# Who copies the queries, when the output projection's operand is made, and when GpSimd masks its blocks

## The edit

Three things. In half 1 VectorE copies the queries by residue, with a semaphore of its own, and ScalarE the keys only. The delta rule's half of `hb` is made before the last merge, and the output projection waits for each half of the operand at the weight section that first uses it (0 and 2 of 4); half 1's job is a tick shorter. GpSimd starts its first two masked blocks when VectorE's first T is written, and not when A is.

```diff
@@ mixer_ticks
         t.append(("att", u, 0))
+        if h == 0 and u == UNITS:
+            t.append(("conv", 0, 0))
...
     if h:
-        t += [("idle", 0, 0)] * 3 + [("merge", 3, 0), ("merge", 3, 1), ("idle", 0, 0), ("merge", 3, 2), ("merge", 3, 3)]
-    t += [("conv", k, 0) for k in range(2)]
+        t += [("conv", 0, 0)] + [("idle", 0, 0)] * 2
+        t += [("merge", 3, 0), ("merge", 3, 1), ("idle", 0, 0), ("merge", 3, 2), ("merge", 3, 3)]
+    t += [("conv", 1, 0)]
@@ GpSimd, chunk
-                            pool.wait_ge(delta["A_ready"], n + 1)
+                            pool.wait_ge(delta["T_first"], n + 1)
                             block_of_a(0)
                             block_of_a(1)
@@ TensorE, rgroup
+                    if mix0 is not None and j in (0, 2):
+                        pe.wait_ge(delta["mix_lo"], mix0 + 1 + j // 2)
@@ TensorE, qk
-                            pe.wait_ge(attn["k_class"], 2 * hd + 2)
+                            pe.wait_ge(attn["k_class"], hd + 1)
+                            pe.wait_ge(attn["q_class"], hd + 1)
@@ TensorE, the stream (half 0; half 1 likewise with 4 and mix0=2)
-            pe.wait_ge(delta["mix_lo"], 2)
             job[0] = norm(1, 4)
             for _ in range(2):
-                rgroup(hb, 4, TT, 2)
+                rgroup(hb, 4, TT, 2, mix0=0)
@@ ScalarE
-                        if h and u >= 0 and u % 4 < 2 and u // 4 + 1 < AH:
-                            by_residue(u // 4 + 1, u % 4 == 0)
-                    elif what == "load" and h and l >= 6:
-                        by_residue(0, l == 6)
+                        if h and u >= 0 and u % 4 == 0 and u // 4 + 1 < AH:
+                            keys_by_residue(u // 4 + 1)
+                    elif what == "load" and h and l == 6:
+                        keys_by_residue(0)
...
-                            act.wait_ge(attn["outT_psum"], 12 if h else 4)
+                            act.wait_ge(attn["out_psum"], (h + 1) * UNITS)
@@ VectorE
+                def queries_by_residue(hd):
+
+                    dve.wait_ge(attn["qk_in0"] if hd % 2 == 0 else attn["qk_in1"], 96 * (AH // 2 + hd // 2 + 1))
+                    if hd >= 2:
+                        dve.wait_ge(attn["scores"], UNITS + 4 * (hd - 1))
+                    dve.tensor_copy(q_class(hd), q_asis[:, hd % 2, :, :].bitcast(F32).rearrange("p b (c r) -> p b r c", r=TT)).then_inc(attn["q_class"], 1)
...
+                        if h and u >= 0 and u % 4 == 1 and u // 4 + 1 < AH:
+                            queries_by_residue(u // 4 + 1)
+                    elif what == "load" and h and l == 7:
+                        queries_by_residue(0)
```

More of the change, by code:

```diff
@@ L386, in hybrid_layer @@
             "neg_max", "probs", "pT_psum", "pT_sbuf", "out_psum", "out_sbuf", "outT_psum", "outT_sbuf",
-            "k_class", "stat_out", "stat_in", "merge_diff", "merge_exp", "out_merged", "outT_sum")}
+            "k_class", "q_class", "stat_out", "stat_in", "merge_diff", "merge_exp", "out_merged", "outT_sum")}
         memo = {n: sem("m_" + n) for n in (
@@ L1072, in cgran, with rgroup @@
                         tick()
-            def rgroup(op, n, tiles, subs, act0=None):
+            def rgroup(op, n, tiles, subs, act0=None, mix0=None):
                 xh, xl = op
@@ L1493, in _ @@
             finish()
-            pe.wait_ge(delta["mix_lo"], 4)
             for _ in range(2):
-                rgroup(hb, 4, TT, 2)
+                rgroup(hb, 4, TT, 2, mix0=2)
             job[0] = norm(4, 7)
@@ L1795, in chunk, with keys_by_residue @@
                         act.activation(arena[:, VNEW, :], SB[1][:], ACT.Copy).then_inc(delta["vnew_sbuf"], 1)
-                def by_residue(hd, keys):
+                def keys_by_residue(hd):
                     act.wait_ge(attn["qk_in0"] if hd % 2 == 0 else attn["qk_in1"], 96 * (AH // 2 + hd // 2 + 1))
@@ L1801, in by_residue @@
                         act.wait_ge(attn["scores"], UNITS + 4 * (hd - 1))
[L1802 to L1806, removed]
+                    act.activation(k_class(hd), strided(flat(k_asis[:, hd % 2, :, :])).bitcast(F32), ACT.Copy).then_inc(attn["k_class"], 1)
                 def exp(u):
```

## What the kernel has to compute

```python
x = x + 0.5 * post(swiglu(pre(x)))                   # width 2816
h = pre(x)
qa, ka, va, za, aa, ba, qb, kb, vb = split(h @ w_in)
o_a = gdn_mixer(qa, ka, va, za, aa, ba)              # group A: gated delta rule, 4 heads x 128
o_b = dilated_mixer(qb, kb, vb)                      # group B: 8 heads x 64, branches (128,1), (512,4), (2048,16)
x = x + post(concat(o_a, o_b) @ w_out)
x = x + post(cross_attention(pre(x), norm(mem)))     # 4 heads, 256 memory tokens
x = x + 0.5 * post(swiglu(pre(x)))
```

## Baseline

| | us |
|---|---|
| time, median of 3 runs (2454.43 to 2455.96) | 2454.53 |
| profiled execution | 2454.38 |
| its span, first to last instruction | 2452.7 |
| TensorE busy (99%) | 2419.0 |
| VectorE busy (51%) | 1239.4 |
| ScalarE busy (39%) | 962.9 |
| GpSimd busy (18%) | 442.5 |
| chain that ended last: TensorE's share | 96% |
| ScalarE's copy of queries by residue (L1805), one of 8 | 2.04 |
| ScalarE's copy of keys by residue (L1803), one of 8, mean | 2.03 |
| VectorE's split of a weight tile, 128x1024 (L2051), mean | 1.235 |
| VectorE's masking multiply of A, 128x512 (L2345), mean | 0.692 |

### Its profile

The page is one execution under the profiler, slowest core; times in us unless marked ns, Lnnn a source line. Parts: engine busy times, 40 slices in busy tenths (PEclk is TensorE's granted clock), DMA queues, the critical chain, the costliest instruction groups (busy, mean ns, idle before and its releaser), DMA issues.

```text
span 2452.7 us, 31975 instructions
## 1 busy us (share of the span) xinstructions
PE 2419.0 (99%) x12800; PEld 2005.9 (82%) x12800; DVE 1239.4 (51%) x2012; ACT 962.9 (39%) x1503; POOL 442.5 (18%) x605
## 2 busy tenths in 40 slices
PE   8999999999999999999999999999999999999997
PEld 7888888888888888888888877888788888888886
DVE  6353334673555534468845475445453536433334
ACT  6332223432333224645434343487253434322222
POOL 1442000201222221122112242332020012100001
PEclk9999999999999999999999999999999999999998
DMA  7644333535322235344344341664343244533331
GB/s 218 195 153 130 95 95 98 161 92 166 95 61 69 70 103 145 114 166 127 87 119 140 93 127 60 166 144 103 123 130 110 86 146 163 172 95 103 95 95 69
DMA packets 333522, 293.04 MB, mean 119 GB/s; under 512 B 14528, under 2 KB 272832, under 8 KB 332864
## 3 DMA queue, kind: packets, MB, share of 16 engines
q1 hardware_dynamic: 297856, 204.56, 28.1%
q0 software_dynamic: 34336, 86.18, 11.6%
q10 hardware_dynamic: 1184, 0.27, 0.1%
HBM read 257.34 MB, written 33.62 MB: 119 GB/s over the span
## 4 chain that ended last, share of the span: by engine, by line
PE 96%; DVE 1%; ACT 1%; issue 1%; POOL 0%; DMA 0%; SPq 0%; DVEq 0%; ACTq 0%; POOLq 0%
PE acc L1066 18%; PE acc L1068 18%; PE acc L1067 18%; PE acc L1092 10%; PE acc L1094 10%; PE acc L1093 10%; PE side L1332 2%; PE side L1147 1%; PE side L1390 1%; PE side L1256 1%; PE side L1313 1%; PE side L1227 1%; PE side L1239 1%; PE side L1293 0%; PE side L1160 0%
## 5 line engine op out<-in xcount | busy, mean ns | idle before, releaser
L2051 DVE TENSOR_TENSOR w_lo<-w_raw,w_hi 128x1024 fp32r<-128x1024 f32 x384 | 474.1, 1235 | 526.1 <-ACT w_hi L1569 524.3
L1569 ACT ACTIVATE w_hi<-w_raw 128x1024 fp32r<-128x1024 f32 x384 | 405.8, 1057 | 557.4 <-PE acc L1094 314.6
L1066 PE MATMUL acc<-ha_hi,w_hi 128*128 128x512 f32 (+1 forms) x960 | 380.8, 397 | 0.0
L1066 PE MATMUL acc<-hb_hi,w_hi 128*128 128x512 f32 x960 | 373.6, 389 | 0.0
L1068 PE MATMUL acc<-hb_hi,w_lo 128*128 128x512 f32 x960 | 373.5, 389 | 0.0
L1067 PE MATMUL acc<-hb_lo,w_hi 128*128 128x512 f32 x960 | 373.4, 389 | 0.0
L1068 PE MATMUL acc<-ha_hi,w_lo 128*128 128x512 f32 (+1 forms) x960 | 368.6, 384 | 0.0
L1067 PE MATMUL acc<-ha_lo,w_hi 128*128 128x512 f32 (+1 forms) x960 | 367.7, 383 | 0.0
L1092 PE MATMUL acc<-w_hi,act_hi 128*128 128x512 f32 x688 | 273.8, 398 | 0.0
L1094 PE MATMUL acc<-w_lo,act_hi 128*128 128x512 f32 x688 | 268.4, 390 | 0.0
L1093 PE MATMUL acc<-w_hi,act_lo 128*128 128x512 f32 x688 | 268.1, 390 | 0.0
(11 more groups left out here) (405 smaller groups left out, 3378.3 us busy)
## 6 DMA issues: line engine op xcount, KB each, us to landing
w_raw<-in_ffn_w_gate SPq DMA_DIRECT2D x88, 512.0 KB, 3.7
w_raw<-in_ffn_w_up SPq DMA_DIRECT2D x88, 512.0 KB, 3.7
w_raw<-in_ffn_w_down SPq DMA_DIRECT2D x88, 512.0 KB, 3.4
w_raw<-in_w_in SPq DMA_DIRECT2D x56, 512.0 KB, 3.8
x_dram<-xbuf POOLq DMA_DIRECT2D x24, 512.0 KB, 3.0
xbuf<-x_dram POOLq DMA_DIRECT2D x24, 512.0 KB, 6.2
w_raw<-in_w_out SPq DMA_DIRECT2D x16, 512.0 KB, 3.5
w_raw<-in_mem_wq SPq DMA_DIRECT2D x16, 512.0 KB, 4.0
```

What stands on the lines that cost most here:

```text
L1066: pe.matmul(out, hi[:, k, 0:m], xh[:, k, 0:n], start=(k == 0), stop=False)
L1569: act.activation(w_hi[:, j % RING, :], w_raw[:, j % RING, :], ACT.Copy).then_inc(w_hi_ok, 1)
L2051: dve.tensor_tensor(w_lo[:, j % RING, :], w_raw[:, j % RING, :], w_hi[:, j % RING, :].bitcast(F32), ALU.subtract).then_inc(w_lo_ok, 1)
```

## Timing with the edit

Change in run time: -0.24%.

The changed kernel takes 2449.15 us (median of 11 runs, 2448.71 to 2450.97); the kernel before took 2454.53 us beside it (11 runs, 2452.74 to 2456.76). The ratio is 0.9976, 95% interval 0.9968 to 0.9984: faster, by 5.4 us between the medians. The profiled execution took 2449.53 us, its span 2447.8 us (before: 2454.38 and 2452.7).

What follows compares the result with a forecast made beforehand. TensorE was taken to bound the kernel, busy 2419.0 of 2452.7 us. Operand and clock 3.9 us, GpSimd's blocks 2.2 us and queries 0 sum to 6.1 us off, so 2448.4 us, range 2445.0 to 2452.0.

Steps and rivals of the forecast that it cites:

- GpSimd's blocks behind T: Half 1's delta-rule chunks: with GpSimd's masked blocks started after VectorE's first T, T leaves about 1 us earlier; 2.2 of 3.1 us counted.
- The expected payback: Same chunks: part of the 3.1 us returns because GpSimd's blocks now collide with the next VectorE operations; 2.2 us stay counted.
- all of 3.9 us back: Output projection, end of half 1: operand's first half ready earlier, second wanted later; 2.2 us wait plus 1.7 us clock regained.
- the wait's term: Output projection, end of half 1: TensorE's whole wait for the operand's low part goes, 2.2 us.
- The clock: Behind the operand's wait: granted clock of 0.74, 0.50 and 0.91 in three 2 us stretches no longer falls, 1.7 us back.
- I count 0: Attention in half 1: ScalarE gets 8 x 2.04 us lighter, but no row shows TensorE waiting for the queries' copy; 0 us.
- The slower side: Half 1: eight query copies of about 1.2 us delay VectorE's maxima, all exposed on TensorE, 9.6 us, giving 2458 us; slower 0.08.

## Looking back

### Why the prediction was right in its time, and which of its steps missed

The prediction was 2448.4 us, in a range from 2445.0 to 2452.0; the measured time is 2449.15 us. The main cause of the gain is that TensorE, 99% busy, waits less at three places, and that in the two profiles of the changed kernel its clock no longer falls to half behind such a wait. Between instructions that are the same in both profiles, the last chunks of half 1 took 119.0 us where they had taken 121.0, and the stretch with attention and projection behind them 274.05 us where it had taken 277.63. The 3.6 us of that stretch are 1.5 us of the wait for the projection's operand (2.24 to 0.75 us), 1.7 us of clock, and 0.4 us of a gap before the attention's scores. Made alone, the parts show these prices too: the last chunks took 118.9 to 119.0 us in all four profiles with GpSimd's blocks put behind T and 121.0 us in all four without. The stretch behind them, less the clock lost in it, took 275.9 us before, 274.5 us with the operand's part alone, 275.6 us with the queries' copy moved alone, and 274.0 us with the whole change.

The times of the runs agree as far as they go. Made alone, each part's lowest group of runs lies 2.3 us (GpSimd's blocks, 2450.6 us), 1.4 us (operand, 2451.6 us) and 0.2 us (queries, 2452.8 us) below the one lowest run of the kernel before on that chip, 2452.97 us; the sum is 3.9 us. The median of the whole change lies 3.6 and 4.0 us below the lowest run of before beside it (2449.15 and 2452.74 us in one comparison, 2449.02 and 2453.05 us in the other). That the lowest group is the one in which the clock did not fall is shown by profiles for the queries' part and for the whole change, and only inferred for the others. The rest of the 5.4 us between the medians, 1.4 to 1.8 us, is near the 1.7 us of one fall of the clock.

**GpSimd's blocks behind T: right, in size too.** 2.2 us were counted, and with GpSimd's blocks alone put behind T the profiled execution took 2452.19 us against 2454.38, with the clock lost alike in both: 2.2 us, 2.0 of them in the last chunks of half 1. The mechanism shows in the durations of the profile before: GpSimd's block started at 1453.06 us and such a block takes 1.28 us at the least, so it ended at 1454.34 us; T, started at 1453.37 us, ended at 1455.03 us, which is 1454.34 plus the 0.69 us that T takes undisturbed. It waited for the whole block. The Trainium skill's page "SBUF — State Buffer" (section "Who interferes with whom") says that a VectorE instruction with two inputs in SBUF and a GpSimd instruction that reads SBUF exclude each other for a whole instruction, and the one issued first goes first; this case's trace agrees, with those numbers. The expected payback came as well: in one chunk of the changed kernel VectorE's low part of an activation took 1.75 us instead of 0.68, a copy 1.50 instead of 0.42, and TensorE waited 1.15 us for VectorE behind them.

**The operand: "all of 3.9 us back" missed.** The prediction took both the wait for the projection's operand and the clock behind it as won. The wait of 2.24 us did not go to nothing. VectorE now makes the second half's low part (2.29 us) just ahead of emptying the accumulator that the projection's first matmul needs, and TensorE waits 0.75 us for that. So the wait's term was 1.5 us and not 2.2. The reason given, that each half is wanted at its own weight section, was not what earned it: with only the order changed, and the projection still waiting for both halves at once, the kernel took 2451.87 us, with the split waits as well 2451.78 us. In the changed kernel the second half's low part ends at 1742.41 us, before the projection's first matmul starts (1743.16 us), so a later wait for it could save nothing.

**The clock: a term of a right size, wrongly taken as fixed.** 1.7 us lost at half clock behind the operand's wait is what the profile of before shows, and the profile of after shows 1.00 there. But with only the copy of the queries moved, the same wait of 2.24 us was followed by a clock of 1.00. With only the operand's part, the clock was at 0.52 and 0.63 near 1606 us, behind gaps of 1.3 and 0.4 us that were there before too, and with only the order of the operand's halves changed it was at 0.54 and 0.61 there. In each of the four profiles with a fall, at either place, it cost 1.7 us. The Trainium skill's page "TensorE: Matmul & The Clock Gate" (section "What's actually happening") gives two levels, 1.2 GHz when idle and 2.4 GHz when busy; the rows agree on the levels (0.50 and 1.00). What decides in which run a gap of this size costs clock stays open. That the clock falls in some runs and not in others is the likely reason why the medians of the parts alone don't add up: they lie 3.9, 4.4 and 3.3 us below the kernel before on that chip, 11.6 us together, and the whole change only 5.4 to 5.6 us below the kernel before in its two comparisons. No profile shows an execution of the highest group of before, near 2456.5 us.

**The copy of the queries: "I count 0" missed, by little.** The prediction had found no row in which TensorE waits for ScalarE's copy of the queries. TensorE did wait for it, once: 0.42 us before the next head's scores, which start 0.09 us after ScalarE's copy ends. The trace puts this gap down to "issue", so the list of waits for that copy was empty; the reading stopped there. VectorE's copy takes 1.1 us where ScalarE's took 2.03, and the gap is gone. Beside the other two parts it was worth 0.8 us between medians (2449.80 and 2449.02 us), and 0.6 us between profiles that lost no clock (274.60 and 273.97 to 274.05 us for attention and projection).

**The slower side did not come.** It had VectorE's eight copies of the queries, about 1.2 us each, all exposed on TensorE. They took 1.08 to 1.13 us, and no wait of TensorE for them is in the trace.

That the time came out 0.75 us from the forecast is in part luck. The two misses went opposite ways: 0.7 us less for the operand, 0.4 to 0.6 us more for the queries. And the forecast starts from a kernel whose runs are spread over groups: of the 11 runs of before beside the changed kernel one lies at 2452.74 us, five from 2454.18 to 2454.53 us and five from 2455.96 to 2456.76 us, so that with one of the middle five in the upper group the median would have been near 2456 us.

### What to carry to other kernels

When one engine is 99% busy, add up its few waits one by one, those without a named releaser too, and look at what stands next in the queue of the engine that is waited for: the operand's wait turned into a smaller one for the accumulator behind it. Where VectorE and GpSimd hold each other up, as T and the masked blocks do here, let the one on the critical path start first, and look for what meets GpSimd later. Compare gains of a few microseconds only between runs that lost clock alike; a median over several groups can show a gain in a place that the edit never touched. The distance between two instructions that are the same in both profiles, less the clock lost between them, gave the parts here to some 0.2 us.

### What the runs showed of the hardware

- A gap of 2.24 us on TensorE was followed by half the clock in the profile of before (0.74, 0.50, 0.91 in three stretches of 2 us), and again with only GpSimd's blocks put behind T (0.64, 0.50 in two), and by full clock with only the copy of the queries moved, with the same instructions on both sides.
- Gaps of 1.3 and 0.4 us close together were followed by a lower clock in two profiles (0.52 and 0.63; 0.54 and 0.61) and by full clock in three others. Each fall, at either place, cost 1.7 us.
- VectorE's first T took 0.69 us in all eight chunks with GpSimd's blocks behind it, and 1.65 to 1.67 us with them beside it.
- The copy by residue of 128x1024 fp32 took ScalarE 2.00 to 2.06 us and VectorE 1.08 to 1.13 us.
